# Moving two weight splits of GpSimd into the step loop of the linear-attention solve, and two output tiles of the previous head group ahead of the last chunk's products

## Chip, cores and metric

One core of a Trainium2 chip runs the whole program. The metric is device time in microseconds (us) of one execution. The kernel before has a median of 2211.89 us over 3 runs (2198.14 to 2217.51).

## What is computed

Two blocks one after the other on 512 tokens of width 1024, in float32. The first block mixes by pooling and by stick-breaking attention and has a gated MLP. The second has a gated delta rule layer (GDN, 16 value heads, 16 meta tokens ahead of the 512), then latent attention (MLA). The change is in the GDN layer alone:

```python
def step(state, xs):                       # per chunk, after the solve (m + eye) sol = rhs
    v_new = u_c - w_c @ state
    o_c = qd_c @ state + a_c @ v_new
    state = state * gl_c + kd_c.T @ v_new
...
y = (rmsnorm(o) * out_norm * silu(z)) @ w_out      # the out projection of the layer
```

## The kernel before

**Weights.** All weights stream through a ring of 4 slots (RING), one panel of 128x1024 after the other. For each panel SyncE issues a DMA into `raw`, ScalarE copies the rounded high half into `wsp` (`split_high`, L249, named `split_ahead(j)` inside a group), GpSimd computes the low half (`split_low`, L254, `low(j)` inside a group), and TensorE multiplies three times (high by high, high by low, low by high: `mm3`, L259 to L261). `split_low` waits on `hi_ready`, a count that ScalarE raises in the order of the panels. Both `split_ahead(j)` and `low(j)` treat the panel that lies two behind panel j (AHEAD = 2), so `low(10)` waits for `split_ahead(10)`.

**Groups.** The GDN layer works on four groups of four heads. Group 0 is written out once (`first`), groups 1 to 3 are the iterations of a loop that each engine runs for itself (`mla_loop`). A group is, in this order: projections of q, k, v, z (`project`), the step loop, the recurrence over five chunks (c = 0 is the 16 meta tokens).

**Step loop.** The triangular system is inverted level by level, in 27 steps s, each a level and a chunk. In a step, GpSimd masks the matrix into one of two buffers `CL[s % 2]` (L579), and waits before that until TensorE has read this buffer two steps ago; TensorE multiplies CL by U (here q(s), L2012); ScalarE evicts the result into `QS` (L893); TensorE issues `join(s - 1)` (L1981) and a transpose `turn_u(s - 2)` (L1995) behind q(s); VectorE updates U (L1400) and the transposed copy (L1413). At s = 5 and s = 9 ScalarE also runs `split_ahead(10)` and `split_ahead(11)`, behind its eviction of that step. All queues are in the order of the program. GpSimd runs `low(10)` and following only behind the 27 steps.

**Recurrence and out projection.** In chunks 2 to 4 of groups 1 to 3 TensorE also multiplies the *previous* group's gated output (`YX`) by the out weights: 8 tiles `out_tile(0)` to `out_tile(7)` of 24 matmuls each, all in PSUM banks 6 and 7. Tile m therefore waits for `add_out(m - 1)` (L1450), with which VectorE adds tile m - 1 to the accumulator. In a chunk TensorE issues: transposes (L2077, L2079), `decay_rows` (L1869), the product with the state (ks, L2090), `norm_o` of the chunk before (L2034), U by R (vn, L2106), then the two or three products with VN (L2120, L2128, L2133). Tiles stand in the places in which it would wait for VectorE or ScalarE. The last chunk (c = 4) has no state update and no decay scale; its tiles before are 5 (behind ks), the first half of 6 (behind vn), the second half of 6 (behind L2133), and 7 behind the last `norm_o`.

**End of a group.** Behind the last `norm_o` come ScalarE's logarithm and exponential (L906, L908), VectorE's `store` (L1420), `gate_y` (L1433), ScalarE's `high_y` (L923) and VectorE's `low_y` (L1439). The next group begins on VectorE with two small copies (L1258, L1261, semaphore `g_smg`), for which TensorE waits behind its first 48 projection matmuls, ahead of `decay_rows` (L1869). Behind group 3 TensorE goes on with out tiles that read `YX` as `low_y` leaves it (L2147 and following).

Of the kernel before, what the change touches and what calls it, by code (L numbers as in the profile page):

```python
# [81 lines left out]
def build(nc, A, out):  # L82
    ctx = ExitStack()
    with ctx:
# [393 lines left out]
        def gst(i, n, k):  # L478

            return i * n + k  # L480
# [33 lines left out]
        @block.gpsimd  # L514
        def _(pool):
            for p in range(P_PAIR + AHEAD):
                split_low(pool, p)
            with pool.Fori(0, (P_FF - P_PAIR) // RING) as i:
                for j in range(RING):
                    split_low(pool, P_PAIR + AHEAD + j, i, RING)  # L520
            norm_add_odd(pool, "nA", N1, REAL)

            pool.memset(F[:, 0:KT * SEQ], 0.0).then_inc(sem("acc_zero"), 1)
            with pool.Fori(0, (P_GDN - P_FF) // RING) as i:
                for j in range(RING):
                    split_low(pool, P_FF + AHEAD + j, i, RING)
            norm_add_odd(pool, "nB", N1, REAL)
            pool.memset(F[:, 0:KT * T], 0.0).then_inc(sem("acc_zero"), 1)
            def gdn_group(g, first):
                def low(j):  # L530
                    p, i, length = gdn_panel(j, g)
                    split_low(pool, p + AHEAD, i, length)

                def scale_m(c):

                    n = tokens(c)[1]
                    at = gst(g, CHUNKS, ORDER.index(c) + 1)
                    m = M[c][0:n, :, 0:n]
                    pool.wait_ge(sem("g_m1"), at)
                    pool.tensor_tensor(m, m, smg[0:n, 0, c, :].unsqueeze(2).to_broadcast([n, HG, n]), ALU.mult)\  # L540
                        .then_inc(sem("g_m2"), 1)

                def first_level(c):

                    n = tokens(c)[1]
                    k = ORDER.index(c)
                    at = gst(g, CHUNKS, k + 1)
                    pool.wait_ge(sem("g_m2"), at)
                    if k >= 2:
                        pool.wait_ge(sem("g_t0"), at - 2)  # L550
                    pool.tensor_tensor(C0[k % 2][0:n, :, 0:n], M[c][0:n, :, 0:n],
                                       mats[0:n, LEVEL, 0:n].unsqueeze(1).to_broadcast([n, HG, n]),
                                       ALU.mult).then_inc(sem("g_c0"), 1)
                for j in range(4):
                    low(j)
                scale_m(1)
                first_level(1)
                low(4)
                scale_m(2)
                first_level(2)  # L560
                low(5)
                scale_m(3)
                scale_m(4)
                low(6)
                first_level(3)
                first_level(4)
                low(7)
                scale_m(0)
                first_level(0)
                low(8)  # L570
                low(9)
                for s, (l, c) in enumerate(STEPS):
                    n = tokens(c)[1]
                    if s == 0 and not first:

                        pool.wait_ge(sem("z_lo"), gst(g, 4, 0))
                    if s >= 2:
                        pool.wait_ge(sem("g_q"), gst(g, NS, s - 1))
                    pool.tensor_tensor(CL[s % 2][0:n, :, 0:n], M[c][0:n, :, 0:n],  # L579
                                       mats[0:n, LEVEL + l, 0:n].unsqueeze(1).to_broadcast([n, HG, n]),  # L580
                                       ALU.mult).then_inc(sem("g_cl"), 1)
                for j in range(10, 12 if first else 16):
                    low(j)
            mla_loop(pool, gdn_group)
            for t in range(4):
                split_low(pool, P_KV - 4 + AHEAD + t)
            norm_add_odd(pool, "nC", N2, ALL)
            pool.memset(F[:, 0:KT * T], 0.0).then_inc(sem("acc_zero"), 1)
            for p in range(P_KV + AHEAD, P_MLA + AHEAD):
                split_low(pool, p)  # L590
            def mla_group(g, first):
                for j in range(MLA_FIRST if first else 12):
                    p, i, length = mla_panel(j, g)
                    split_low(pool, p + AHEAD, i, length)
            mla_loop(pool, mla_group)
            for t in range(4):
                split_low(pool, PANELS - 4 + AHEAD + t)
            norm_add_odd(pool, "nD", N2r, REAL)
# [470 lines left out]
        def _(dve):  # L1069
# [184 lines left out]
            def gdn_group(g, first):  # L1254
# [187 lines left out]
                def add_out(m):  # L1442
                    if first:
                        return
                    if m % 2:
                        tile_used(12 + m // 2)
                    else:
                        dve.wait_ge(sem("out_half"), gst(g, 4, m // 2 + 1 - 4))
                    dve.wait_ge(sem("g_add"), gst(g, 8, m + 1 - 8))
                    dve.tensor_tensor(two(accT[:, m, :]), two(accT[:, m, :]), acc2(6), ALU.add)\  # L1450
                       .then_inc(sem("g_add"), 1)
                for c in range(CHUNKS):
# [10 lines left out]
                        copy_z(1 + c)  # L1463
                    if c == 3:
                        add_out(2)
                    if c:
                        dve.wait_ge(sem("g_ks"), later)
                        dve.tensor_tensor(R[0:n, :, :], bank(3, n, P), heads(smg[0:n, 3, c, :], n, P), ALU.mult)\
                           .then_inc(sem("g_r1"), 1)
                        dve.wait_ge(sem("g_r1"), later)  # L1470
                        dve.wait_ge(sem("g_vb"), at)
                        dve.tensor_tensor(R[0:n, :, :], VB[0:n, :, :], R[0:n, :, :], ALU.subtract)\
                           .then_inc(sem("g_r"), 1)
                    if c in (2, 3, 4):
                        add_out((0, 3, 5)[c - 2])
                    if c < LATER:
                        if c:
                            dve.wait_ge(sem("g_su"), later)
# [5 lines left out]
                    if c:  # L1484
# [7 lines left out]
                                          pairs(QKV[:, 2:4, o:o + n], P, n), ALU.mult).then_inc(sem("g_qd"), 1)  # L1492
                        store(c - 1)
                        silu_z(c - 1)
                    if c in (2, 3):
                        add_out((1, 4)[c - 2])
                    if c < LATER:

                        dve.wait_ge(sem("g_su"), gst(g, LATER, c + 1))
# [5 lines left out]
                        clamp(dve, nth_z(g, c), zsig)  # L1505
                for t in range(4):
                    gate_y(t, LATER - 1)
                add_out(6)
                store(LATER)
                gate_y(0, LATER)  # L1510
                gate_y(1, LATER)
                gate_y(2, LATER)
                add_out(7)
                low_y(0)
                gate_y(3, LATER)
                low_y(1)
# [144 lines left out]
        def _(pe):  # L1661
# [177 lines left out]
            def gdn_group(g, first):  # L1839
# [209 lines left out]
                    if a == 1 and k1 == KT:  # L2049
                        last.then_inc(used, 1)  # L2050

                def out_tile(m, k0=0, k1=4):

                    if first:
                        return
                    if k0 == 0:
                        if m % 2 == 0:
                            ready(12 + m // 2)
                        if m == 0:
                            pe.wait_ge(sem("z_copy"), gst(g, 4, 4))  # L2060
                        else:
                            pe.wait_ge(sem("g_add"), gst(g, 8, m))
                    for kt in range(k0, k1):
                        if m == 0:
                            pe.wait_ge(sem("z_lo"), gst(g, 4, kt + 1 - 4))
                        last = mm3t(pe, 6, *part(12 + m // 2, 4 * (m % 2) + kt), YX, kt, kt == 0, kt == 3)
                    if k1 == 4:
                        last.then_inc(used if m % 2 else sem("out_half"), 1)
                for c in range(CHUNKS):
                    o, n = tokens(c)  # L2070
                    at, later = gst(g, CHUNKS, c + 1), gst(g, LATER, c)
# [9 lines left out]
                    if c:  # L2081
                        if c > 1:
                            pe.wait_ge(sem("g_oln"), at - 2)
                        decay_rows(2, c).then_inc(sem("g_gr2"), 1)
                        if c == 3:
                            out_tile(2)
                        pe.wait_ge(sem("g_s"), later)
                        pe.wait_ge(sem("g_vns"), at - 1)
                        for q in range(2):
# [3 lines left out]
                        if c == 1:  # L2093
                            gate_half(3, 0, 0, 2)
                            norm_o(c - 1)
                            gate_half(3, 0, 2)
                        else:
                            out_tile((0, 3, 5)[c - 2])
                            norm_o(c - 1)
                        pe.wait_ge(sem("g_r"), later)  # L2100
                    else:
# [6 lines left out]
                    last.then_inc(sem("g_vn"), 1)  # L2108
                    if c < 2:
                        gate_half(2 + c, 1)  # L2110
                    elif c < LATER:
                        out_tile(3 * c - 5)
                    else:
                        out_tile(6, 0, 2)
                    if c:
                        pe.wait_ge(sem("g_qd"), later)
                        pe.wait_ge(sem("g_store"), at - 1)
# [15 lines left out]
                        last = pe.matmul(quads(4, h, P, n), VN[0:n, h, :], AT[c][0:n, h, 0:n],  # L2133
                                         start=c == 0, stop=True, skip_group_check=True)
                    last.then_inc(sem("g_o"), 1)
                out_tile(6, 2)
                norm_o(CHUNKS - 1)
                out_tile(7)
            mla_loop(pe, gdn_group)
            pe.wait_ge(sem("g_vb"), CHUNKS * NG)  # L2140
            pe.wait_ge(sem("g_oln"), CHUNKS * NG)
# [296 lines left out]
```

## Time and profile before

| | us |
|---|---|
| median of 3 runs | 2211.89 |
| lowest, highest | 2198.14, 2217.51 |
| the profiled execution | 2198.14 |
| its span (first to last instruction) | 2196.3 |
| PE busy | 2036.9 (93%) |
| mean granted TensorE clock | 0.973 |
| DVE, ACT, POOL busy | 1000.3, 859.7, 761.5 |

The profiled execution is the fastest of the three runs. A timeline row gives start, duration, engine, line, operation, output and inputs, how many instructions it merges, and in brackets the idle time of the engine just before it, with what ended it. PE rows overlap (their ends are modelled), so the time that TensorE takes for a row is read from one start to the next.

### The profile page before, as it was taken

To read this page: it belongs to the slowest core of one execution; us is meant where nothing else is said; L and a number is where in the kernel's file an instruction comes from. 1 tells how busy PE (TensorE), PEld (TensorE's weight loads), DVE (VectorE), ACT (ScalarE), POOL (GpSimd) and SP (SyncE) were. 2 spreads that over 40 slices of the span, in tenths; PEclk is the share of its full clock that TensorE was granted. 3 is DMA by queue.
4 is the path that set the end of the run, shared out by engine and by line. 5 is a ranking of instruction groups with operands and counts; after the bars stand their busy time and mean duration, and the time that the engine had idled before them with its cause. 6 is when DMAs were issued, how large, how long until landed. Compare 5 with 4: busy or idle time off the path is not lost.

```text
span 2196.3 us, 32942 instructions
## 1 busy us (share of the span) xinstructions
PE 2036.9 (93%) x12221; PEld 1704.4 (78%) x12293; DVE 1000.3 (46%) x1693; ACT 859.7 (39%) x1540; POOL 761.5 (35%) x402
## 2 busy tenths in 40 slices
PE   6999998899999979989999999999956999999994
PEld 4677777577878769989999999999945767777773
DVE  6422132613123257457545645664545455454554
ACT  4556532423232245236334523642323343333422
POOL 3232243444353425504631651364221312222222
PEclk9999999899999989999999999999978999999997
DMA  5122133132232312001111201211111111121211
GB/s 176 48 68 67 58 91 91 48 106 77 85 115 83 100 50 78 10 20 58 40 30 50 78 17 33 59 49 30 49 59 49 60 37 58 49 62 43 67 48 39
DMA packets 37962, 133.59 MB, mean 61 GB/s; under 512 B 5329, under 2 KB 5585, under 8 KB 37457
## 3 DMA queue, kind: packets, MB, share of 16 engines
q1 hardware_dynamic: 37552, 127.57, 19.2%
q10 hardware_dynamic: 288, 4.33, 0.5%
q8 instruction: 85, 1.39, 0.3%
q14 instruction: 37, 0.30, 0.0%
HBM read 127.62 MB, written 4.26 MB: 60 GB/s over the span
## 4 chain that ended last, share of the span: by engine, by line
PE 52%; DVE 8%; ACT 2%; issue 2%; DMA 0%; POOL 0%; DVEq 0%; POOLq 0%; ACTq 0%
PE ps L259 9%; PE ps L261 8%; PE ps L260 8%; PE ps L1981 4%; PE ps L2012 4%; PE ps L2297 3%; PE ps L2266 2%; PE ps L2265 2%; PE ps L1995 2%; DVE aux_f L1276 2%; PE ps L1869 1%; PE ps L2287 1%; PE ps L2128 1%; PE ps L2133 1%; PE ps L1882 1%
## 5 line engine op out<-in xcount | busy, mean ns | idle before, releaser
L254 POOL TENSOR_TENSOR wsp<-raw,wsp 128x1024 fp32r<-128x1024 f32 x231 | 555.6, 2410 | 1215.7 <-ACT wsp L249 1215.6
L259 PE MATMUL ps<-h_split,wsp 128*128 128x264 f32 (+1 forms) x1536 | 534.2, 348 | 35.7 <-DVE h_split L387 28.7
L260 PE MATMUL ps<-h_split,wsp 128*128 128x264 f32 (+1 forms) x1536 | 521.3, 339 | 0.0
L261 PE MATMUL ps<-h_split,wsp 128*128 128x264 f32 (+1 forms) x1536 | 521.0, 339 | 0.0
L259 PEld LDWEIGHTS ps<-h_split,wsp 128*128 128x128 f32 x1536 | 293.4, 191 | 76.9 <-issue 34.8
L261 PEld LDWEIGHTS ps<-h_split,wsp 128*128 128x128 f32 x1536 | 292.8, 191 | 32.7
L260 PEld LDWEIGHTS ps<-h_split,wsp 128*128 128x128 f32 x1536 | 293.7, 191 | 31.4
L249 ACT ACTIVATE wsp<-raw 128x1024 fp32r<-128x1024 f32 x231 | 241.2, 1050 | 112.9 <-PE ps L261 111.3
L259 PE MATMUL ps<-y_split,wsp 128*128 128x512 f32 x448 | 178.9, 399 | 7.1 <-ACT work L744 3.3
L260 PE MATMUL ps<-y_split,wsp 128*128 128x512 f32 x448 | 176.8, 395 | 0.0
L261 PE MATMUL ps<-y_split,wsp 128*128 128x512 f32 x448 | 176.5, 394 | 0.0
L893 ACT ACTIVATE qs_f<-ps 128x512 f32<-128x512 f32 (+2 forms) x108 | 56.4, 522 | 154.5 <-PE ps L2012 154.5
L259 PEld LDWEIGHTS ps<-y_split,wsp 128*128 128x128 f32 x448 | 84.8, 189 | 27.7 <-issue 8.1
L1981 PE MATMUL ps<-qs_f,ov 128*128 128x128 f32 (+2 forms) x864 | 101.5, 258 | 0.6
L261 PEld LDWEIGHTS ps<-y_split,wsp 128*128 128x128 f32 x448 | 84.5, 189 | 19.1
L260 PEld LDWEIGHTS ps<-y_split,wsp 128*128 128x128 f32 x448 | 84.5, 189 | 18.3
L1400 DVE TENSOR_TENSOR aux_f<-aux_f,ps 128x256 f32<-128x256 f32 (+2 forms) x108 | 42.5, 393 | 122.6 <-PE ps L1981 122.6
L1981 PEld LDWEIGHTS ps<-qs_f,ov 128*128 128x128 f32 (+2 forms) x864 | 89.4, 172 | 2.5
L1211 DVE TENSOR_TENSOR work<-work,ps 128x512 f32<-128x512 f32 x32 | 22.0, 688 | 151.7 <-PE ps L261 151.7
L259 PE MATMUL ps<-y_late,wsp 128*128 128x264 f32 x256 | 75.8, 296 | 8.6 <-DVE work L1450 4.3
L1613 DVE TENSOR_REDUCE tiny<-ps 128x1 f32<-128x144 f32 (+1 forms) x64 | 32.5, 507 | 112.6 <-PE ps L2269 112.6
L579 POOL TENSOR_TENSOR aux_f<-ov,mats 128x512 f32<-128x512 f32 (+1 forms) x52 | 62.7, 1206 | 50.4 <-PE ps L2012 50.4
(328 smaller groups left out, 3478.5 us busy)
## 6 DMA issues: line engine op xcount, KB each, us to landing
raw<-in_w SPq DMA_DIRECT2D x231, 512.0 KB, 3.6
x_home<-x_res ACTq DMA_DIRECT2D x1, 2112.0 KB, 6.7
x_res<-x_home ACTq DMA_DIRECT2D x1, 2112.0 KB, 9.1
x_res<-in_x SPq DMA_DIRECT2D x4, 512.0 KB, 5.4
out<-x_res SPq DMA_DIRECT2D x8, 256.0 KB, 2.1
mats<-in_mats SPq DMA_DIRECT2D x1, 1088.0 KB, 8.5
rope<-in_rope SPq DMA_DIRECT2D x1, 528.0 KB, 5.2
small<-in_w_pool SPq DMA_DIRECT2D x1, 256.0 KB, 11.2
```

Source lines behind the costliest of these rows:

```text
L249: act.activation(wsp[:, s, 0, :], raw[:, s, :], ACT.Copy).then_inc(hi_ready, 1)
L254: pool.tensor_tensor(wsp[:, s, 1, :], raw[:, s, :], wsp[:, s, 0, :].bitcast(F32), ALU.subtract).then_inc(lo_ready, 1)
L259: pe.matmul(o, wh, xh, start=start, stop=False)
L260: pe.matmul(o, wh, xl, start=False, stop=False)
L261: return pe.matmul(o, wl, xh, start=False, stop=stop)
L579: pool.tensor_tensor(CL[s % 2][0:n, :, 0:n], M[c][0:n, :, 0:n], mats[0:n, LEVEL + l, 0:n].unsqueeze(1).to_broadcast([n, HG, n]), ALU.mult) ...
L893: act.activation(QS[s % 2][0:rows, :, start:n], PS[0:rows, s % 2, :].rearrange("p (h n) -> p h n", h=HG)[:, :, start:n], ACT.Copy).then_in ...
L1276: dve.scalar_tensor_tensor(out=shifted, in0=x, scalar=cwg[:, 4 * t + k:4 * t + k + 1], in1=shifted, op0=ALU.mult, op1=ALU.add)\
L1981: last = pe.matmul(PS[first_, 2 + b, h * P + second.start:h * P + n], TN[c][first_, h, first_], QS[b][first_, h, second], start=True, stop ...
L1995: last = pe.transpose(quads(4 + k % 2, h, n, n), U[c][0:n, h, 0:n], mat(IDENT, n))
L2012: last = pe.matmul(PS[first_, s % 2, h * P + second.start:h * P + n], CL[s % 2][second, h, first_], U[c][second, h, second], start=True, s ...
L2297: last = pe.matmul(o_bank(b), VT[0:n, c, h * P:(h + 1) * P], PT[b][0:n, c, :], start=c == 0, stop=c == i + 1)
```

## The change

Three engines' programs of the GDN group change. On GpSimd `low(10)` and `low(11)` move from behind the step loop into it, behind the mask of step 5 and of step 9, in all four groups. On TensorE the last chunk gets the pattern of chunk 3: tile 5 behind `decay_rows`, tile 6 behind ks, tile 7 behind vn, and nothing but `norm_o` behind the products. VectorE's `add_out(5)`, `(6)`, `(7)` follow. Tiles of chunks 2 and 3 stay where they are; the number of instructions stays the same on each engine.

```diff
@@ GpSimd
                                        ALU.mult).then_inc(sem("g_cl"), 1)
-                for j in range(10, 12 if first else 16):
-                    low(j)
+                    if s in (5, 9):
+                        low(10 + (s - 5) // 4)
+                if not first:
+                    for j in range(12, 16):
+                        low(j)
@@ VectorE
                     if c == 3:
                         add_out(2)
+                    if c == 4:
+                        add_out(5)
...
                     if c in (2, 3, 4):
-                        add_out((0, 3, 5)[c - 2])
+                        add_out((0, 3, 6)[c - 2])
...
-                    if c in (2, 3):
-                        add_out((1, 4)[c - 2])
+                    if c in (2, 3, 4):
+                        add_out((1, 4, 7)[c - 2])
...
                 for t in range(4):
                     gate_y(t, LATER - 1)
-                add_out(6)
                 store(LATER)
                 gate_y(0, LATER)
                 gate_y(1, LATER)
                 gate_y(2, LATER)
-                add_out(7)
                 low_y(0)
@@ TensorE
                         decay_rows(2, c).then_inc(sem("g_gr2"), 1)
-                        if c == 3:
-                            out_tile(2)
+                        if c > 2:
+                            out_tile(3 * c - 7)
...
                         else:
-                            out_tile((0, 3, 5)[c - 2])
+                            out_tile(3 * c - 6)
                             norm_o(c - 1)
...
-                    elif c < LATER:
+                    else:
                         out_tile(3 * c - 5)
-                    else:
-                        out_tile(6, 0, 2)
...
-                out_tile(6, 2)
                 norm_o(CHUNKS - 1)
-                out_tile(7)
```

## Rows read from the trace of the kernel before

**Rows 1.** The page: TensorE's share, and the granted clock in 40 slices.

```profile
PE 2036.9 (93%) x12221; PEld 1704.4 (78%) x12293; DVE 1000.3 (46%) x1693; ACT 859.7 (39%) x1540; POOL 761.5 (35%) x402
PEclk9999999899999989999999999999978999999997
```

**Rows 2.** Windows (length, busy and count per engine, clock, DMA): a step loop; 975 to 980.

```profile
1255.70:1310.50 54.80, 54.76 (x520) 52.94 (x532) 23.53 (x56) 15.45 (x28) 31.72 (x29) 1.00 0.05 17
...
975.00:980.00 5.00, 5.00 (x34) 4.97 (x33) 1.73 (x3) 1.59 (x4) 0.00 (x0) 0.75 0.00 0
```

**Rows 3.** Timeline of the step loop of group 2, around steps 6 and 10.

```profile
1267.60 1.27 POOL L579 TENSOR_TENSOR work<-ov,mats 128x512 f32<-128x512 f32 x1 [0.34 <-PE ps L2012]
1270.46 1.05 ACT L249 ACTIVATE wsp<-raw 128x1024 fp32r<-128x1024 f32 x1
1270.65 1.06 PE L2012 MATMUL ps<-aux_f,work 128*128 128x128 f32 x8
...
1277.87 1.04 ACT L249 ACTIVATE wsp<-raw 128x1024 fp32r<-128x1024 f32 x1
1279.08 1.06 PE L2012 MATMUL ps<-aux_f,work 128*128 128x128 f32 x8
```

**Rows 4.** The split's line on GpSimd in the GDN layer: minimum, median, maximum ns.

```profile
L254 POOL TENSOR_TENSOR wsp<-raw,wsp x56: 2331/2390/2610, 872.4 to 1596.5; 128x1024 fp32r<-128x1024 f32 x56
```

**Rows 5.** Two idle gaps of TensorE, and windows with the clock around each.

```profile
335.63 0.63 PE L259 MATMUL ps<-h_split,wsp 128*128 128x512 f32 x1 [3.93 <-DVE h_split L1185]
404.98 0.77 PE L259 MATMUL ps<-h_split,wsp 128*128 128x512 f32 x1 [3.71 <-DVE h_split L387]
...
336.00:338.00 2.00, 2.00 (x6) 1.56 (x5) 0.00 (x0) 0.47 (x1) 2.00 (x2) 0.50 0.00 0
338.00:340.00 2.00, 2.00 (x7) 1.58 (x7) 0.00 (x0) 0.00 (x0) 2.00 (x1) 0.69 0.29 84
...
409.00:411.00 2.00, 2.00 (x6) 1.61 (x5) 1.93 (x3) 0.69 (x2) 0.00 (x0) 0.52 0.00 0
```

**Rows 6.** Timeline of TensorE, group 2: chunk 3's gap, then chunk 4 to group 3.

```profile
1354.10 1.02 PE L2090 MATMUL ps<-ov,work 128*128 128x256 f32 x4
1355.50 0.39 PE L259 MATMUL ps<-y_late,wsp 128*128 128x264 f32 x1 [0.37 <-DVE work L1450]
...
1365.88 0.60 PE L2079 MATMUL ps<-mats,work 128*128 128x128 f32 x4
1377.62 1.05 PE L2034 MATMUL ps<-ov,mats 128*128 128x128 f32 x8
1379.73 0.39 PE L259 MATMUL ps<-y_late,wsp 128*128 128x264 f32 x1 [1.06 <-DVE work L1450]
1384.37 0.39 PE L259 MATMUL ps<-h_split,wsp 128*128 128x264 f32 x1 [1.48 <-issue]
1390.28 1.95 PE L1869 MATMUL ps<-mats,smg 128*128 128x128 f32 x16
```

**Rows 7.** Timeline of group 0's end, where no tile lies between.

```profile
985.25 1.06 PE L2133 MATMUL ps<-ov 128*128 128x128 f32 x8
986.99 1.16 PE L2034 MATMUL ps<-ov,mats 128*128 128x128 f32 x8 [0.69 <-ACT ov L943]
991.52 0.71 DVE L1439 TENSOR_TENSOR y_late<-small,y_late 128x528 fp32r<-128x528 f32 x1 [0.27 <-ACT y_late L923]
994.26 0.22 DVE L1258 COPY smg<-sm 128x120 f32 x1
994.79 0.37 PE L1869 MATMUL ps<-mats,smg 128*128 128x128 f32 x1 [0.83 <-DVE cwg L1261]
```

**Rows 8.** Timeline: VectorE's turn into group 3, and TensorE behind group 3.

```profile
1388.65 0.23 DVE L1258 COPY smg<-sm 128x120 f32 x1 [2.23 <-issue]
...
1575.36 1.05 PE L2034 MATMUL ps<-ov,mats 128*128 128x128 f32 x8
1582.21 0.36 PE L259 MATMUL ps<-y_late,wsp 128*128 128x264 f32 x1 [1.57 <-DVE y_late L1439]
```

More of the change, by code:

```diff
@@ L2050, in gate_half, with out_tile @@
                         last.then_inc(used, 1)
-                def out_tile(m, k0=0, k1=4):
+                def out_tile(m):
                     if first:
                         return
[L2056 to L2060, printed above, removed]
-                        else:
-                            pe.wait_ge(sem("g_add"), gst(g, 8, m))
-                    for kt in range(k0, k1):
+                    if m % 2 == 0:
+                        ready(12 + m // 2)
+                    if m == 0:
+                        pe.wait_ge(sem("z_copy"), gst(g, 4, 4))
+                    else:
+                        pe.wait_ge(sem("g_add"), gst(g, 8, m))
+                    for kt in range(4):
                         if m == 0:
@@ L2066, in out_tile @@
                         last = mm3t(pe, 6, *part(12 + m // 2, 4 * (m % 2) + kt), YX, kt, kt == 0, kt == 3)
-                    if k1 == 4:
-                        last.then_inc(used if m % 2 else sem("out_half"), 1)
+                    last.then_inc(used if m % 2 else sem("out_half"), 1)
                 for c in range(CHUNKS):
@@ L2110, in gdn_group @@
                         gate_half(2 + c, 1)
-                    elif c < LATER:
+                    else:
                         out_tile(3 * c - 5)
-                    else:
-                        out_tile(6, 0, 2)
                     if c:
```

## The prediction

> **What bounds the kernel now.** The page comes first: TensorE is busy 93% of the span, and its clock is at 0.9 or above in nearly all slices [rows 1]. The windows show that the step loops of the GDN layer are no exception: in group 2's, TensorE is busy for 54.76 of 54.80 us, GpSimd for 31.72, and the granted clock is 1.00 [rows 2]; the other three loops read the same. So whatever makes TensorE wait there is added to the time, one for one. The timelines then show how near the other engines are. In the step loop GpSimd masks CL(6) from 1267.60 to 1268.87 and TensorE reads it at 1270.65 [rows 3]: a slack of 1.8 us. In the last chunk TensorE waits once (idle 1.06 us ahead of tile 7, for `add_out(6)`), and 1.48 us at the turn of its loop [rows 6].
>
> **The change, part by part.**
>
> *1. low(10) and low(11) inside the step loop.* `low(10)` waits for ScalarE's `split_ahead(10)`, which stands behind the eviction of step 5 and runs from 1270.46 to 1271.51 [rows 3]. GpSimd's queue is in order, so CL(6) now stands behind low(10). Then:
> - low(10) starts at 1271.51 plus a hand-over, for which I take 0.07 us, an estimate below the finest gap that these rows resolve: 1271.58. It takes 2.39 us (median of 56, 2.33 to 2.61) [rows 4]: 1273.97.
> - CL(6) takes 1.27 us [rows 3]: 1275.24. TensorE can start q(6) at 1275.3 where it started at 1270.65 [rows 3]: 4.65 us late.
> - At step 9: the split runs from 1277.87 to 1278.91, so low(11) ends at 1281.37, CL(10) at 1282.64, and q(10) starts at 1282.7 where it started at 1279.08 [rows 3]: 3.6 us late, if steps 6 to 9 keep their pace.
>
> Nothing covers this: `join(5)` and the transpose stand behind q(6) in TensorE's queue. What is late next is everything, since the loop is filled by TensorE to 99.9% [rows 2], so nothing is caught up later. CL(7) follows CL(6) at once and is ready 1.3 us after it, before TensorE is through with q(6) and `join(5)`. Per group 4.65 + 3.6 = 8.25 us; the calls are under no test for `first`, so four groups pay: **33.0 us**. The two operations that leave the space behind the loop give back nothing: tile 0, the first reader of low(10)'s panel, comes two chunks later, and ahead of the loop's end no wait of TensorE names GpSimd. What SyncE now loads earlier (its DMA waits on the same count) is not waited for either.
>
> *2. What the eight waits do to the clock.* TensorE would stand still for about 4.6 and 3.6 us in eight places. The nearest rows are two gaps of 3.93 and 3.71 us, ending at 335.63 and 404.98 [rows 5]. In both the granted clock fell to 0.50, that is 1.2 instead of 2.4 GHz. After the first it was back after 338 plus 62% of 2 us, so at 339.2, 3.6 us after the restart; after the second at 410.9 (0.52 in the window to 411), 5.9 us after. Work that is bound by TensorE loses half of that: 1.8 to 3.0 us. I take 2.0 for each, nearer to the first, since that gap too came out of dense matmuls: 8 x 2.0 = **16 us**. The bounds are 0 (no fall) and 8 x 3.0 = 24.
> The Trainium skill, page "TensorE: Matmul & The Clock Gate", section "HAM oscillation — how this bites in real kernels", describes a matmul loop that waits once per tile and pays for the half clock again after each wait, not once. By that rule all eight waits pay; with a single fall this term would be 2 us instead of 16. The two gaps of this trace agree, one fall each.
>
> *3. The last chunk rearranged.* Tile 5 behind `decay_rows` fills no wait (ks follows at once now). I add up TensorE's work from the chunk's start at 1365.88. Before: `norm_o` (L2034) at +11.74, the next group's projection at +18.49, its `decay_rows` at +24.40 [rows 6]. After, three things come ahead of `norm_o` that were not there:
> - 72 matmuls of tiles instead of 48; 48 take 5.9 us (1384.37 to 1390.28 [rows 6]), so 24 more take 2.95.
> - the wait for `add_out(5)` between ks and tile 6. Chunk 3 has the same pattern: 1.40 us from ks to the next tile [rows 6]. I take half of it, 0.7, as wait and the rest as the product's own time. Tile 7 follows vn like tile 4, without a wait.
> - ScalarE's square behind L2133, which nothing covers now. Group 0's end has that order: TensorE idle 0.69 us ahead of `norm_o`, by modelled ends [rows 7]; I take 0.8.
>
> So `norm_o` starts at 11.74 + 2.95 + 0.7 + 0.8 = +16.2. Behind it come its own 0.9 us and the turn of the loop (1.48 us idle, 1.6 from start to start): the projection at +18.7, against +18.5. The wait of 1.06 us ahead of tile 7 is gone, and the two new ones eat it up.
> But `norm_o` now stands right ahead of the next group, and what hangs on it becomes late: VectorE's copies for the next group. Group 0's end shows that chain without tiles: `norm_o` at 986.99, the last copies from 994.26, `decay_rows` at 994.79, 7.8 us behind [rows 7]. In the loop VectorE's turn adds 2.23 us [rows 8]: 10.0. TensorE arrives after 0.9 + 1.6 + 5.9 = 8.4 and waits 1.6 us. Its `decay_rows` comes at +26.2 instead of +24.4, at two turns: 2 x 1.8 = **3.6 us**.
> Behind group 3 the first tile needs `low_y(0)`, which ends 991.52 + 0.71 - 986.99 = 5.24 us behind `norm_o` [rows 7]: +21.4. Before it started 1582.21 - 1575.36 = 6.85 us behind a `norm_o` at +11.74, at +18.6 [rows 8]: 2.8 us late. The idle time there, 4.4 us, is as long as those of part 2, so I add 2 us for the clock: **4.8 us**. Bounds of part 3: if VectorE's 2.23 us shrinks as its queue has more time, 0 at the turns; if the clock falls at the turns too, 2 us more on each. With the wait before tile 7 as the only effect, it would be a gain of 3 x 1.06 = 3.2 us.
>
> *Sum*: 33.0 + 16 + 3.6 + 4.8 = 57 us. On the profiled execution, 2198.1 us (span 2196.3), that makes 2255. That run is the fastest of three, whose mean is 2209.2, 11 us above; the forecast is 2255 + 11 = **2266 us**.
>
> **Rivals.**
> *B, the waits without the half clock.* For it: 8 waits lie in loops where TensorE is otherwise full, and the wait of 1.06 us at tile 7 [rows 6] is followed by no fall. Against it: both gaps of 3.7 to 3.9 us [rows 5]. Time: 2198 + 33 + 3.6 + 2.8 = 2237, plus 11: 2248.
> *C, the splits vanish in GpSimd's idle time (not slower).* GpSimd is idle for 23 of 55 us of a loop [rows 2], and two splits need 4.8. It decides whether low(10) can begin when CL(5) ends: if the high half were there by then, CL(6) would be late by 2.39 - 1.8 = 0.6 us only. For that ScalarE's split would have to end 4 us earlier than its row; it stands behind q(5)'s eviction, and q(5) behind CL(5). Only part 3 would remain: 2198 + 8 = 2206, plus 11: 2217, within 1%.
> *D, the clock stays low for the rest of the loop.* From q(6) to the loop's end are some 35 us, which would double: 4 x 35 = 140 us more instead of 16, near 2390. Against it: after waits in group 0's recurrence, with matmuls of the same size, the clock read 0.75 from 975 to 980 [rows 2], so it recovers within such work.
> *E, the rearranged chunk gains.* Only tile 7's wait goes and nothing comes: -3.2 instead of +8, 11 us less on either of A and B. This moves the time inside the range and decides no sign.
>
> **How the numbers follow.** The forecast (A: waits and half clock) gets 0.76, B 0.13, C 0.07, D 0.02, anything else 0.02. For A alone: part 2 at 8 instead of 16 and part 3 at 0 give 2198 + 41 = 2239 in the fastest run, 2250 at the mean; part 2 at 24 and 2 x 2 us more at the turns give 2267, 2278 at the mean and 2286 if measured like the slowest run of before. B lies at 2248. So the range is 2242 to 2286; it leaves out C, D and the low end of B. A change within 1% is about what a measurement of this kernel can't tell from none. Faster by over 1%: 0.02; within 1%: C, 0.07; slower by over 1%: A, B, D and the rest, 0.91.
>
> **What the profile after would show.** Part 1: in each group two idle times of GpSimd released by ScalarE's L249 instead of TensorE, a 2.4 us L254 row between masks, and TensorE's q(6) and q(10) waiting 4 to 5 and 3 to 4 us for GpSimd L579; the loop's length from first to last mask 8 us longer, or 12 with the clock. Part 2: granted clock 0.5 in windows right behind q(6) and q(10); 1.00 there means B. Part 3: TensorE waiting about 1.6 us for L1261 at two turns and over 4 us for L1439 behind group 3. The prediction is wrong if q(6) follows `turn_u(3)` without a wait (C), if the loops grow by more than 20 us each (D), or if TensorE waits elsewhere in the recurrence, for a panel for instance.

## The result and the profile after

| | before | after |
|---|---|---|
| median, us | 2210.61 (4 runs) | 2264.68 (4 runs) |
| lowest, highest | 2198.14, 2217.51 | 2263.72, 2268.48 |
| ratio to before | | 1.0254, 95% interval 1.0207 to 1.0302 |
| the profiled execution, its span | 2198.14, 2196.3 | 2267.79, 2266.0 |
| mean granted TensorE clock | 0.973 | 0.957 |

The change makes the kernel 54 us slower; 2266 was forecast. The medians differ by 54 us and the two profiled executions by 69.7: the first profile of the kernel before was its fastest run, and experiment e7 shows below what it lacked.

The page after, which answers to [rows 1]: the same instructions, TensorE with a smaller share of a longer span.

```profile
PE 2067.4 (91%) x12221; PEld 1728.7 (76%) x12293; DVE 1006.5 (44%) x1693; ACT 859.6 (38%) x1540; POOL 760.3 (34%) x402
```

The windows from the first to the last mask of the four step loops after, in the columns of [rows 2] (length, busy time and count of PE, PEld, DVE, ACT and POOL, clock, DMA share, GB/s):

```profile
880.27:947.41 67.14, 59.34 (x518) 57.08 (x530) 25.45 (x56) 15.45 (x28) 36.08 (x30) 0.92 0.09 29
1076.20:1142.68 66.48, 58.68 (x519) 56.18 (x531) 25.42 (x56) 15.45 (x28) 36.07 (x30) 0.92 0.10 30
1289.44:1356.75 67.31, 59.52 (x519) 57.12 (x531) 25.42 (x56) 15.45 (x28) 36.08 (x30) 0.92 0.09 28
1505.61:1572.41 66.80, 59.01 (x519) 56.59 (x531) 25.42 (x56) 15.45 (x28) 36.04 (x30) 0.92 0.10 29
```

Together 267.7 us, against 218.5 before (54.40, 54.72, 54.69 and 54.70): 49.2 us more, 12.3 per loop. TensorE is idle for 7.8 us in each, where it was idle for 0.04, and the clock's mean is 0.92 instead of 1.00. GpSimd's 4.5 us more per loop (36.1 instead of 31.6) are the two splits that came in.

TensorE's waits in the GDN layer after, longest first (engine, tile, line, what it waited for: us in total, times, longest):

```profile
PE ps L2015 <- POOL work L579: 31.0, 8, 4.4
PE ps L259 <- issue: 6.6, 2, 3.4
PE ps L259 <- DVE y_late L1442: 4.2, 1, 4.2
...
PE ps L1872 <- DVE cwg L1264: 3.0, 1, 3.0
```

The first row is the forecast in one line: eight waits for a mask that did not exist before, four of 4.4 and four of 3.4 us. (The last row is at group 0's end and has nothing to do with the change; e7 comes back to it. Lines of TensorE and VectorE are 3 higher than before.) The timeline of group 2's loop, steps 5 and 6, after, shows how one of them comes about; it answers to [rows 3]:

```profile
1304.19 1.05 ACT L249 ACTIVATE wsp<-raw 128x1024 fp32r<-128x1024 f32 x1
...
1305.32 2.34 POOL L254 TENSOR_TENSOR wsp<-raw,wsp 128x1024 fp32r<-128x1024 f32 x1 [4.33 <-ACT wsp L249]
1307.62 1.26 POOL L579 TENSOR_TENSOR work<-ov,mats 128x512 f32<-128x512 f32 x1
...
1308.93 2.08 PE L2015 MATMUL ps<-aux_f,work 128*128 128x128 f32 x8 [4.39 <-POOL work L579]
```

GpSimd stands still for 4.33 us until ScalarE's half is there, splits for 2.34, masks for 1.26, and only then TensorE goes on. Its eight matmuls of q(6) take 2.08 us where they took 1.06 [rows 3]. That is the half clock, in the windows behind this restart:

```profile
1307.00:1309.00 2.00, 0.07 (x1) 0.07 (x1) 0.00 (x0) 0.00 (x0) 2.00 (x3) 0.85 0.36 31
1309.00:1311.00 2.00, 2.00 (x9) 2.00 (x10) 0.00 (x0) 0.00 (x0) 1.10 (x1) 0.50 0.58 231
1311.00:1313.00 2.00, 2.00 (x17) 1.86 (x17) 0.62 (x2) 0.60 (x1) 1.27 (x1) 0.80 0.00 0
1313.00:1315.00 2.00, 2.00 (x20) 2.00 (x19) 0.94 (x4) 0.60 (x1) 0.31 (x1) 1.00 0.05 8
```

In the first row the clock begins to fall while TensorE still waits; it is back at 2.4 GHz before 1313. The falls are not all alike. By windows of 0.5 us TensorE works at half rate for 2.9 to 3.4 us behind four of the eight waits, and for 4.5 to 6.5 us behind the other four. Step 6 of group 0 is one of the long ones:

```profile
898.00:900.00 2.00, 0.55 (x2) 0.56 (x3) 0.00 (x0) 0.00 (x0) 2.00 (x3) 0.70 0.35 78
...
902.00:904.00 2.00, 2.00 (x13) 1.75 (x14) 0.73 (x2) 0.16 (x1) 0.88 (x1) 0.50 0.00 0
904.00:906.00 2.00, 2.00 (x13) 2.00 (x13) 0.38 (x2) 0.53 (x1) 0.31 (x1) 0.59 0.00 0
```

At the ends of the groups, TensorE's timeline after (the turns into groups 2 and 3, and what follows group 3), which answers to [rows 6] and [rows 8]:

```profile
1213.78 1.16 PE L2037 MATMUL ps<-ov,mats 128*128 128x128 f32 x8 [0.69 <-ACT ov L946]
1218.09 0.58 PE L259 MATMUL ps<-h_split,wsp 128*128 128x264 f32 x1 [3.16 <-issue]
1226.24 0.94 PE L1872 MATMUL ps<-mats,smg 128*128 128x128 f32 x7
...
1435.20 0.58 PE L259 MATMUL ps<-h_split,wsp 128*128 128x264 f32 x1 [3.40 <-issue]
...
1648.94 0.56 PE L259 MATMUL ps<-y_late,wsp 128*128 128x264 f32 x1 [4.21 <-DVE y_late L1442]
```

From the last `norm_o` to the projection it is 4.31 us (4.56 at the other turn). The forecast had 2.5. `decay_rows` (L1872) then follows the 48 matmuls without a wait, but these take 8.15 us (7.22 at the other turn) instead of 5.91. The clock fell at the turn:

```profile
1214.00:1216.00 2.00, 0.93 (x8) 0.74 (x7) 0.84 (x2) 0.99 (x2) 0.00 (x0) 1.00 0.85 254
1216.00:1218.00 2.00, 0.00 (x0) 0.00 (x0) 1.54 (x4) 0.70 (x2) 0.00 (x0) 0.56 0.00 0
1218.00:1220.00 2.00, 1.91 (x8) 1.91 (x9) 1.73 (x5) 1.97 (x5) 0.00 (x0) 0.50 0.03 8
```

### The profile page after: what moved, and what is told of

Read it like the earlier page. It is cut to its first block, busy times and chain, and to the rows that moved or that the text cites. A ratio compares the mean times of both kernels' runs of the same rounds, so it can differ in the third digit from the quotient of the medians.

```text
span 2266.0 us, 32942 instructions
## 1 busy us (share of the span) xinstructions
PE 2067.4 (91%) x12221; PEld 1728.7 (76%) x12293; DVE 1006.5 (44%) x1693; ACT 859.6 (38%) x1540; POOL 760.3 (34%) x402
## 3 DMA queue, kind: packets, MB, share of 16 engines
q10 hardware_dynamic: 288, 4.33, 0.5%
## 4 chain that ended last, share of the span: by engine, by line
PE 48%; DVE 7%; issue 5%; POOL 3%; ACT 2%; DMA 0%; POOLq 0%; DVEq 0%; ACTq 0%
PE ps L259 9%; PE ps L260 8%; PE ps L261 8%; PE ps L2294 3%; PE ps L2015 3%; PE ps L1984 3%; PE ps L2263 2%; PE ps L2262 2%; DVE aux_f L1279 1%; PE ps L1998 1%; PE ps L1872 1%; POOL wsp L254 1%; PE ps L2284 1%; POOL work L579 1%; PE ps L2132 1%
## 5 line engine op out<-in xcount | busy, mean ns | idle before, releaser
L1984 PE MATMUL ps<-qs_f,ov 128*128 128x128 f32 (+2 forms) x864 | 106.7, 267 | 0.6
L1984 PEld LDWEIGHTS ps<-qs_f,ov 128*128 128x128 f32 (+2 forms) x864 | 95.0, 181 | 2.7 <-issue 0.4
L2015 PE MATMUL ps<-aux_f,work 128*128 128x128 f32 (+2 forms) x448 | 57.1, 271 | 31.2 <-POOL work L579 31.0
```

Source lines behind the costliest of these rows:

```text
L1984: last = pe.matmul(PS[first_, 2 + b, h * P + second.start:h * P + n], TN[c][first_, h, first_], QS[b][first_, h, second], start=True, stop ...
L2015: last = pe.matmul(PS[first_, s % 2, h * P + second.start:h * P + n], CL[s % 2][second, h, first_], U[c][second, h, second], start=True, s ...
```

## The experiments

Theory T: in the loops the splits make TensorE wait for ScalarE's halves (33 us), the granted clock falls behind each wait (16 us), and the rearranged last chunk costs some us more at the ends of the groups. The rivals are named in the expectations. All ratios are to the kernel before, measured on the same chip as the experiment.

### e1: the splits alone

The kernel before with this edit only:

```diff
-                for j in range(10, 12 if first else 16):
-                    low(j)
+                    if s in (5, 9):
+                        low(10 + (s - 5) // 4)
+                if not first:
+                    for j in range(12, 16):
+                        low(j)
```

> The kernel before with only GpSimd's two splits moved into the step loop (behind the masks of steps 5 and 9); all out tiles stay. Theory T (the splits wait for ScalarE's half, TensorE waits 4.4 and 3.4 us in each of four loops, and the granted clock falls behind each): the four loops grow by about 12 us each, 49 us in all, so about 2259 us, ratio 1.022, with the same eight waits of TensorE for the mask as in the changed kernel. Rival R1 (the rearranged last chunk is what costs): ratio within 1.005.

Measured: 2259.21 us, ratio 1.0211 (1.0184 to 1.0237), 46.7 us more. The waits in the GDN layer show the same eight, and tile 7's waits as before:

```profile
PE ps L2015 <- POOL work L579: 31.0, 8, 4.4
PE ps L259 <- DVE work L1453: 4.3, 6, 1.1
...
PE ps L259 <- issue: 3.2, 2, 1.6
```

The loops are 66.5 to 67.4 us long. So most of the loss, some 47 us, belongs to one half of the change, and R1 falls.

### e2: the tiles alone

The changed kernel with the edit of e1 undone.

> The changed kernel with GpSimd's two splits back behind the step loop, so only the last chunk's tiles are rearranged. Theory T: the loops are as long as before (54.4 to 54.7 us from first to last mask) and only the edges of the groups cost, 8 to 16 us: 2218 to 2226, ratio 1.003 to 1.007. R1: nearly all of the loss is here, ratio 1.02 or more. Rival R2 (the rearrangement gains the 3 us of tile 7's wait): ratio 0.998 to 0.999.

Measured: 2223.95 us, ratio 1.0053 (1.0035 to 1.0071): 11.7 us more, 7.7 to 15.7. The loops are as before, 54.4 to 54.7 us. Its first turn (at the second, 5.29 us lie between `norm_o` and the projection, with 4.13 us idle):

```profile
1191.32 1.16 PE L2034 MATMUL ps<-ov,mats 128*128 128x128 f32 x8 [0.69 <-ACT ov L943]
1195.86 0.58 PE L259 MATMUL ps<-h_split,wsp 128*128 128x264 f32 x1 [3.38 <-issue]
1203.91 1.95 PE L1869 MATMUL ps<-mats,smg 128*128 128x128 f32 x16
```

T's smaller part is real, and R1 and R2 fall. The two parts add up: 46.7 + 11.7 = 58 us, against 56 for the whole change by its own ratio (46 to 67).

### e3 and e4: the same splits in the loop, without the wait for ScalarE

If the wait is what costs, and not the operation, then the splits must be nearly free in the loop once ScalarE's halves are there. e3 moves the splits two steps later, e4 the halves two steps earlier; all else is the changed kernel:

```diff
e3, GpSimd
-                    if s in (5, 9):
-                        low(10 + (s - 5) // 4)
+                    if s in (7, 11):
+                        low(10 + (s - 7) // 4)
e4, ScalarE
-                    if s in (5, 9):
-                        split_ahead(10 + (s - 5) // 4)
+                    if s in (3, 7):
+                        split_ahead(10 + (s - 3) // 4)
```

> The changed kernel with the two splits inside the loop two steps later, behind the masks of steps 7 and 11, where ScalarE's halves have ended (1271.5 and 1278.9 in the trace of before, against 1271.3 and 1279.1 for the ends of masks 7 and 11). Theory T (what costs is the wait for ScalarE, not the 2.4 us of the operation, which fits in GpSimd's idle time): each split makes the next mask at most 0.3 us late, no fall of the clock in the loops, loops 55 to 56 us long, total as e2, 2218 to 2228, ratio 1.003 to 1.008. Rival R3 (GpSimd has no room: each split costs its own 2.4 us and more): loops longer by 5 us or more each, ratio 1.013 or more.

> The changed kernel with ScalarE's two halves moved two steps ahead, behind its evictions of steps 3 and 7; GpSimd's splits stay behind masks 5 and 9. Theory T: the half is there when GpSimd comes to it, mask 6 is at most 0.4 us late, mask 10 not at all; no long wait of TensorE in the loops and no fall of the clock there; ratio 1.003 to 1.008, as e3. R3: the loops stay longer by 5 us or more each, ratio 1.013 or more. If the loops stay at 67 us, the wait for ScalarE was not the cause.

Measured: e3 2227.67 us, ratio 1.0068 (1.0049 to 1.0086); e4 2224.43 us, ratio 1.0061 (1.0037 to 1.0084). Both lie at e2's 1.0053: the loop's share of the loss is gone. The windows of one loop, e3 and then e4:

```profile
1272.00:1327.80 55.80, 55.03 (x518) 52.90 (x531) 24.93 (x55) 15.45 (x28) 37.49 (x30) 1.00 0.12 36
```

```profile
1265.70:1321.20 55.50, 55.08 (x519) 52.84 (x531) 24.37 (x56) 15.44 (x28) 36.12 (x30) 1.00 0.11 34
```

The loops are 55.4 to 55.8 and 55.2 to 55.6 us long, some 1 us over before, the clock reads 1.00, and GpSimd is as busy as in the changed kernel or busier. So GpSimd has the room, and R3 falls. In e4 TensorE still waits 0.4 us for a mask once per loop, as expected; in e3 it waits 0.7, more than the 0.3 expected. What makes it longer stands in GpSimd's timeline of e3: the mask behind the second split takes 2.27 us instead of 1.27, and the next one 1.71.

```profile
1298.00 2.27 POOL L579 TENSOR_TENSOR work<-ov,mats 128x512 f32<-128x512 f32 x1
...
1300.24 1.71 POOL L579 TENSOR_TENSOR aux_f<-ov,mats 128x512 f32<-128x512 f32 x1
```

In the same stretch VectorE runs a multiplication whose inputs both lie in SBUF (L1334), at 1298.47 for 0.67 us and at 1299.83 for 1.00 us, and such overlaps stand at this step in all four loops. Why the two masks are longer was not tested.

### e5: the waits filled with matmuls

What do the eight waits cost by themselves, and what does the clock? e5 lets the waits be and puts matmuls ahead of them whose output q(6) or q(10) overwrites (the trace counts each of these float32 matmuls twice, so 31 of them are 62 rows):

```diff
                     n, first_, second = blocks(l, c)
+                    if s in (6, 10):
+                        pe.wait_ge(sem("g_qs"), gst(g, NS, s - 1))
+                        for _ in range(18 if s == 6 else 13):
+                            pe.matmul(PS[:, s % 2, 0:P], mat(ONES), mat(ONES), start=True, stop=True)
                     pe.wait_ge(sem("g_cl"), gst(g, NS, s + 1))
```

> The changed kernel with matmuls that nothing reads (ones by ones, 128x128) ahead of TensorE's wait for masks 6 and 10: 18 and 13 of them, about 4.0 and 2.9 us at full clock, into the PSUM bank that q(6) or q(10) then overwrites. The waits for the mask stay as long as they were, counted from q(5) and q(9) on; only TensorE no longer stands still in them. Theory T with the clock (about 16 us of the 49 are the half clock behind the eight waits): the clock stays at 1.00 in the loops, which shrink from 67 to about 63 us, and the total falls by 13 to 17 us against the changed kernel, to 2248 to 2252, ratio to before 1.017. Rival R4 (the clock costs nothing, the waits are all): same as the changed kernel, 1.0245.

Measured: 2253.79 us, ratio 1.0182 (1.015 to 1.0213), 10.9 us below the changed kernel's median, less than the 13 to 17 expected, and 13 below its profile. TensorE's timeline at step 6 of group 2, and the window of that loop:

```profile
1300.08 4.18 PE L2005 MATMUL ps<-mats 128*128 128x128 f32 x36
1304.65 1.05 PE L2019 MATMUL ps<-aux_f,work 128*128 128x128 f32 x7 [0.39 <-POOL work L579]
...
1285.20:1348.20 63.00, 62.10 (x580) 59.90 (x593) 25.48 (x56) 15.44 (x28) 36.02 (x30) 1.00 0.10 31
```

With 31 matmuls more (62 rows) the loop is shorter by 4 us, because the clock stays at 1.00. The loops are 62.71, 63.16, 63.00 and 63.03 us long, 251.9 in all. Against the changed kernel's 267.7 this gives the clock's price, **15.8 us**; against 218.5 before it gives the price of the waits, **33.4 us**. R4 falls. By loop the clock's price is 3.3 to 4.4 us for two falls. The medians show 11 of the 16 us; the intervals of the two ratios overlap, so the split rests on the loops' lengths in the traces.

### e6: the turn filled

```diff
                 norm_o(CHUNKS - 1)
+                if not first:
+                    pe.wait_ge(sem("g_add"), gst(g, 8, 8))
+                    for _ in range(12):
+                        pe.matmul(PS[:, 6, 0:P], mat(ONES), mat(ONES), start=True, stop=True)
```

> The changed kernel with 12 matmuls that nothing reads (128x128, 2.7 us at full clock) behind the last norm_o of groups 1 to 3, into bank 6, where tile 7 stood in the kernel before. Theory T2 (TensorE's turn of the loop takes 4.3 to 4.6 us counted from the last wait that it was released from, and work queued behind that wait lies inside it): the next group's projection starts 4.3 to 4.7 us behind norm_o, as in the changed kernel, and the clock doesn't fall at the turns, which gives back 1 to 2 us at each. Rival R5 (the turn is a fixed idle time of 1.5 us or 3.2 us behind the last instruction): the projection starts 2.7 us later, at 7 us.

Measured: 2263.77 us, ratio 1.0229 (1.0199 to 1.0259), no different from the changed kernel. TensorE at the turn, and the clock behind it:

```profile
1212.61 1.16 PE L2037 MATMUL ps<-ov,mats 128*128 128x128 f32 x8 [0.69 <-ACT ov L946]
1213.61 2.84 PE L2139 MATMUL ps<-mats 128*128 128x128 f32 x24
1218.04 0.38 PE L259 MATMUL ps<-h_split,wsp 128*128 128x264 f32 x1 [1.59 <-issue]
...
1218.00:1220.00 2.00, 1.96 (x16) 1.97 (x17) 1.95 (x4) 1.76 (x3) 0.13 (x1) 1.00 0.05 12
```

The projection starts 5.43 us behind `norm_o` (5.52 at the other turn). T2 said 4.3 to 4.7, R5 7: neither number holds. 2.7 us of work moved the projection by about 1 us (from 4.31 and 4.56); the idle time shrank from 3.2 to 3.4 us to 1.6 to 1.7. So most of the added work lies inside the turn, but not all, and an idle rest of 1.6 us stays, as with tile 7 in the kernel before [rows 6]. The clock no longer falls there.

One thing in this edit was not meant as a change: the added matmuls have a semaphore wait of their own, which does not block. Counted from the first matmul behind the last wait in the loop's body, blocking or not, the turn is 4.43 and 4.53 us in e6. By the same count it is 4.56 and 4.64 in the kernel before (from tile 7's first matmul), 4.31 and 4.56 in the changed one (from `norm_o`), and in all twenty turns of the ten profiles it is 4.3 to 4.8, but for three of 5.1 to 5.3. What follows that wait is about 0.9 us of matmuls in some and 2.8 to 3.0 in others. So T2 fits if the last wait counts also where nothing is waited for; the added matmuls without their wait were not run, and why the turn takes this long stays open.

### e7: the kernel before once more

> The kernel before, unchanged, profiled once more: its first profile was its fastest run by 11 us. If the span is near 2209, the windows and the waits show where its runs differ: by theory in falls of the clock and in collisions of GpSimd's splits with VectorE's operations, at the edges and ahead of the GDN layer, not in the step loops, which should again be 54.4 to 54.7 us long.

Measured: 2210.63 us, span 2208.8, 12.5 above the first profile. The loops are again 54.4 to 54.7 us. What the first profile lacked is shown by two things here. At the start of group 1 VectorE's copy of 32 columns meets GpSimd's split, which began 0.14 us before it (VectorE, then GpSimd):

```profile
996.79 2.35 DVE L1261 COPY cwg<-conv_w 128x32 f32 x1
...
996.65 2.46 POOL L254 TENSOR_TENSOR wsp<-raw,wsp 128x1024 fp32r<-128x1024 f32 x1 [58.17 <-ACT wsp L249]
```

The other copies of this line take 0.17 us, and TensorE waits 3.0 us for this one instead of 0.8 [rows 7]. And behind the loops of groups 1 and 2 the clock falls without a long wait:

```profile
1120.00:1122.00 2.00, 1.89 (x25) 1.76 (x27) 0.77 (x2) 0.38 (x1) 2.00 (x2) 1.00 0.00 0
1122.00:1124.00 2.00, 1.49 (x15) 1.26 (x13) 0.74 (x3) 0.00 (x0) 1.52 (x1) 0.86 0.77 219
1124.00:1126.00 2.00, 2.00 (x11) 2.00 (x11) 1.07 (x3) 0.00 (x0) 0.00 (x0) 0.50 0.59 176
```

The falls come and go from run to run, and the collision stands in eight of the ten profiles, missing in the first one and in e6's; kernels with and without the change show both, so neither belongs to the change. Both lie between the first and the last of the four loops, and there this run is 6.5 us longer than the first profile; 2.4 us more lie ahead of the first loop and 3.6 behind the last, and were not followed up. Against this profile the changed one is 57.2 us longer, of which 49.2 lie in the loops and 8.0 outside. The 8.0 is one execution against one, and such falls can move it by some us.

### e8: tile 7 without its wait

From what e2 shows, the place behind the last `norm_o` is a good one for a tile, if it finds its bank free. The kernel before, edited:

```diff
 VectorE
+                add_out(6)
                 for t in range(4):
                     gate_y(t, LATER - 1)
-                add_out(6)
 TensorE
-                    elif c < LATER:
-                        out_tile(3 * c - 5)
                     else:
-                        out_tile(6, 0, 2)
+                        out_tile(3 * c - 5 if c < LATER else 6)
...
-                out_tile(6, 2)
```

> The kernel before with tile 6 whole behind vn (not in two halves) and add_out(6) ahead of the four gate_y, so that tile 7, still behind the last norm_o, finds its bank free. If T2 holds, the last wait of the turn is then norm_o's, and tile 7 (2.9 us) lies inside the turn: the projection starts about 4.4 us behind norm_o instead of 6.75, while norm_o itself is about 0.9 us later (ScalarE's square is uncovered). Gain 1 to 1.5 us at two turns, nothing behind group 3: ratio 0.998 to 1.000. Rival R5: norm_o's 0.9 us is lost and only tile 7's wait of 1.06 us is gained: ratio 1.000.

Measured: 2210.95 us (12 runs), ratio 0.9992 (0.9976 to 1.0008). The projection starts 5.51 and 5.97 us behind `norm_o`, not 4.4 as expected; before it was 6.69 and 6.75. The second turn:

```profile
1386.88 1.16 PE L2034 MATMUL ps<-ov,mats 128*128 128x128 f32 x8 [0.69 <-ACT ov L943]
1387.80 0.37 PE L259 MATMUL ps<-y_late,wsp 128*128 128x264 f32 x1
...
1392.85 0.38 PE L259 MATMUL ps<-h_split,wsp 128*128 128x264 f32 x1 [1.90 <-issue]
```

From tile 7's first matmul, whose wait no longer blocks, it is 4.59 and 5.05 us, again the length of a turn counted from the last wait. Since `norm_o` itself is later by 0.7 us (67.88 us behind group 3's loop, against 67.22 in e7), 0.5 us is gained at one turn and 0.1 at the other, less than this measurement resolves. Whether this version beats the kernel before stays open.

## Why the prediction was right, and where it was not

**What bounds the kernel.** Right: TensorE fills the loops, and what makes it wait there is added one for one. No step behind the loops won anything back.

**Part 1, the eight waits: 33.0 us forecast, 33.4 measured** (e5 against before). The single delays were forecast as 4.65 and 3.6 us; from start to start, q(6) comes 6.32 us behind q(5) instead of 1.77 (4.55 late), and q(10) 5.25 us behind q(9) instead of 1.73 (3.52 late). The chain was the one forecast: ScalarE's half, GpSimd's split, the mask, q(6). e3 and e4 show that it is this order, and not the 2.4 us on GpSimd, that costs. Rival C described what e3 and e4 are, 0.6% over before; in the changed kernel it did not occur.

**Part 2, the clock: 16 us forecast, 15.8 measured.** The mechanism is as forecast. That the sum hits to 0.2 us is luck: the 2.0 us was a choice between 1.8 and 3.0, and the half rate lasted from 2.9 to 6.5 us behind a wait, a spread whose mean it happens to meet. The clock fell behind all eight waits, also behind those of 3.4 us, which are shorter than both gaps of [rows 5]. Rival B (2248) has its experiment in e5, at 2254 with the ends of the groups as they are. The rule that was weighed there, of the Trainium skill, page "TensorE: Matmul & The Clock Gate", section "HAM oscillation — how this bites in real kernels", that a loop pays again after each wait, agrees with this trace: eight falls for eight waits. D did not occur: the clock came back inside the loop.

**Part 3, the ends of the groups: 8.4 us forecast, 11.7 measured (7.7 to 15.7, e2), 8.0 from the profiles (e7).** The sum holds within these intervals, but one of its steps is wrong. Counted from the last chunk's start, as in the prediction:

| | before | forecast | after, turns 1 and 2 |
|---|---|---|---|
| last `norm_o` | +11.74 | +16.2 | +15.7, +15.7 |
| projection | +18.49 | +18.7 | +20.0, +20.2 |
| `decay_rows` | +24.40 | +26.2 | +28.1, +27.5 |

- `norm_o`: right, even 0.5 us earlier, since the wait between ks and tile 6 came out smaller (1.13 us from start to start, not 1.40).
- *The step that failed*: "the turn of the loop (1.48 us idle, 1.6 from start to start)" taken as a constant that moves with the last instruction. In the kernel before, tile 7 stood between the last wait and the turn, and by e6 most of its 2.9 us lay inside the turn. Without the tile the idle time is 3.2 to 3.4 us. e6 puts work back there and the idle time falls to 1.6 again, for 1 us of delay instead of 2.7. The change so took away a cover that the prediction did not see.
- Therefore the forecast wait of 1.6 us for VectorE's copies did not occur at the turns: TensorE came later than they did. What came in its place is the longer turn, and the fall of the clock there, which the prediction had only as a bound. By the table the two turns cost 3.7 and 3.1 us where 1.8 each was forecast.
- Behind group 3: forecast 5.24 us from `norm_o` to the first tile, measured 5.36; 2.8 us late, measured 2.5; idle 4.4 us, measured 4.21. The 2 us for the clock: the next 48 matmuls and their wait took 8.84 us instead of 7.04, so 1.8. With 4.3 us here instead of 4.8, part 3 comes to about 11 us by its own steps, not 8.4.

**The offset.** The 11 us between the first profile and the mean were added without a cause. e7 shows one for about half of it: the collision of the copy, and falls of the clock that come by chance. That 2266 lies within 2 us of the measured median is therefore partly luck, too.

## What to carry to other kernels

Idle time of an engine is room only for work whose inputs are already there: the same two splits cost 47 us where they wait for ScalarE, and a few us two steps later. In these loops, which TensorE fills, waits of 3.4 and 4.4 us cost about half as much again in clock (15.8 us beside 33.4), so price such a wait with the half-rate matmuls behind it. Before moving work away from a loop's end, ask what it covered: an idle time marked "issue" behind it can be the rest of a longer one.

## What was not expected of the hardware

- With 31 matmuls more in each step loop the loop was 3.3 to 4.4 us shorter (e5): work that nobody reads paid for itself by the clock.
- TensorE's turn of a loop shows 1.4 to 1.9 us of idle time with 2.8 to 3.0 us of work queued behind the last wait, and 3.2 to 4.1 with only `norm_o` behind it: from the first matmul behind that wait it takes 4.3 to 4.8 us in 17 of 20 turns (all ten profiles).
- A copy of 32 columns on VectorE took 2.35 us instead of 0.17, and in the changed kernel a multiplication of 16x64 took 2.23 us instead of 0.20, each when it began 0.1 to 0.2 us behind a GpSimd split, and each ended as the split ended. The Trainium skill, page "SBUF — State Buffer", section "Who interferes with whom", calls this an exclusive lock of a port pair that both engines share; these traces agree. The two timeline rows of the second case, from the profile after:

```profile
1318.74 2.34 POOL L254 TENSOR_TENSOR wsp<-raw,wsp 128x1024 fp32r<-128x1024 f32 x1 [4.73 <-ACT wsp L249]
1318.93 2.23 DVE L1334 TENSOR_TENSOR ov<-ov,mats 16x64 f32<-16x64 f32 x1
```
